# Two attention patterns in one PSUM accumulation, in an encoder layer on eight cores

### What does this kernel compute?

```python
DILATED_PATTERNS = ((128, 1), (512, 4), (2048, 16))
...
    scores = jnp.einsum('brnqhd,brnkhd->brnhqk', qblk, kb).astype(jnp.float32) * scale
    ...
    scores = jnp.where(valid[None, None, :, None, :, :], scores, -jnp.inf)
    m = jnp.max(scores, axis=-1, keepdims=True)
    p = jnp.exp(scores - m)
    s = jnp.sum(p, axis=-1, keepdims=True)
    o = jnp.einsum('brnhqk,brnkhd->brnqhd', p / s, vb.astype(jnp.float32))
    lse = (m + jnp.log(s))[..., 0].transpose(0, 1, 2, 4, 3)
...
    w = jax.nn.softmax(jnp.stack(lses, axis=0), axis=0)
    return jnp.einsum('pbsh,pbshd->bshd', w, jnp.stack(outs, axis=0))
```

### What does the change do?

The groups at distance 4 and at distance 16 are joined. One group now takes two blocks of the second pattern and two of the third, for the 512 queries of one residue modulo 4, in one accumulation in PSUM, so a head has eight groups instead of twelve. For that both patterns use the query order of `q16`; in the second pattern the columns of a piece are four runs (of 32 or 64) instead of one, in the queries, the scores, `PT` and `pnum`, and its masks are stored in that order. `q4` and its copy go. The reciprocal, and the product with it, are taken in four quarters over four blocks instead of one whole. All copies of transposed values are made by DVE.

```diff
-N_GROUPS = 12
+N_GROUPS = 8
...
-    groups = ([(1, [0], 4 * g) for g in range(4)] + [(4, [r], 0) for r in range(4)]
-              + [(16, list(range(4 * g, 4 * g + 4)), 0) for g in range(4)])
+    parts = ([(g, 1, [0], 4 * g) for g in range(4)]
+             + [(4 + r, d, [r] if d == 4 else [r, r + 4, r + 8, r + 12], 0) for r in range(4) for d in (4, 16)])
...
+            blocks.append(dict(group=g, d=d, r=residues[0], pieces=pieces, first=parity == 0 and d < 16,
+                               last=parity == 1 and d != 4,
+                               mask=MASK_SECOND[kinds] if d == 4 else 128 * MASK_ROW.index(kinds)))
...
+def columns(t, p):
+    c0, ncol = p["c0"], p["ncol"]
+    if p["d"] == 4:
+        return t[:].rearrange("p (j m) -> p j m", j=4)[:, :, c0 // 4:(c0 + ncol) // 4]
+    return t[:, c0:c0 + ncol]
+
+def queries(q, q16, p):
+    q0, ncol = p["q0"], p["ncol"]
+    if p["d"] == 1:
+        return q[:, q0:q0 + ncol]
+    if p["d"] == 16:
+        return q16[:, q0:q0 + ncol]
+    r, m0 = q0 // 512, q0 % 512 // 4
+    return q16[:].rearrange("p (j r m) -> p r j m", j=4, r=4)[:, r, :, m0:m0 + ncol // 4]
...
# pool_program
-                    h.tensor_copy(out=q4[:].rearrange("p (r m) -> p r m", r=4),
-                                  in_=qT[hd % 2][:].rearrange("p (m r) -> p r m", r=4)).then_inc(s_q4, 1)
...
# pe_scores
             if b == 8:
-                h.wait_ge(s_q4, hd + 1)
-            if b == 16:
                 h.wait_ge(s_q16, hd + 1)
...
-                m = h.matmul(psc[n % 2][:, c0:c0 + ncol], lhsT=kT[sl][:, k0:k0 + 127 * d + 1:d],
-                             rhs=q[:, q0:q0 + ncol], start=False, stop=last)
+                m = h.matmul(columns(psc[n % 2], p), lhsT=kT[sl][:, k0:k0 + 127 * d + 1:d],
+                             rhs=queries(qT[sl], q16, p), start=False, stop=last)
...
# pe_values
-                h.matmul(pnum[bank][:, cols], lhsT=Vd[hd % 2][:, p["v"], :], rhs=PT[n % NP][:, cols],
-                         start=not odd and k == 0, stop=odd and k == len(block["pieces"]) - 1)
-            h.matmul(pden[bank][:], lhsT=ones[:], rhs=PT[n % NP][:], start=not odd, stop=odd).then_inc(s_pv, 1)
+                h.matmul(columns(num, p), lhsT=Vd[hd % 2][:, p["v"], :], rhs=columns(PT[n % NP], p),
+                         start=block["first"] and k == 0, stop=block["last"] and k == len(block["pieces"]) - 1)
+            h.matmul(den[:], lhsT=ones[:], rhs=PT[n % NP][:], start=block["first"], stop=block["last"]).then_inc(s_pv, 1)
...
# act_program: act_vd and its calls go; the reciprocal
-                if n >= N_BLOCKS + 4 and (n - 4) % N_BLOCKS == 0:
-                    hd = (n - 4) // N_BLOCKS - 1
-                    h.wait_ge(s_aD, 8 * (hd + 1))
-                    h.activation(out=accD[hd % 2][:], in_=accD[hd % 2][:], func=AF.Ln).then_inc(s_lnD, 1)
-                    h.wait_ge(s_lnD, hd + 1)
-                    h.activation(out=accD[hd % 2][:], in_=accD[hd % 2][:], func=AF.Exp, scale=-1.0).then_inc(s_reD, 1)
+                if n >= N_BLOCKS + 4 and (n - 4) % N_BLOCKS < 4:
+                    hd, part = (n - 4) // N_BLOCKS - 1, (n - 4) % N_BLOCKS
+                    cols = slice(512 * part, 512 * part + 512)
+                    h.wait_ge(s_aD, 4 * (hd + 1))
+                    h.activation(out=accD[hd % 2][:, cols], in_=accD[hd % 2][:, cols], func=AF.Ln).then_inc(s_lnD, 1)
+                    h.wait_ge(s_lnD, 4 * hd + part + 1)
+                    h.activation(out=accD[hd % 2][:, cols], in_=accD[hd % 2][:, cols], func=AF.Exp,
+                                 scale=-1.0).then_inc(s_reD, 1)
...
# dve_group
+            vN = aN[:].rearrange("p (m j r) -> p r j m", j=4, r=4)[:, r]
+            vD = aD[:].rearrange("p (m j r) -> p r j m", j=4, r=4)[:, r]
+            h.tensor_tensor(out=vN, in0=pnum[bank][:].rearrange("p (j m) -> p j m", j=4), in1=vN,
+                            op=ALU.add).then_inc(s_aN, 1)
+            h.tensor_tensor(out=vD, in0=pden[bank][:].rearrange("p (j m) -> p j m", j=4), in1=vD,
+                            op=ALU.add).then_inc(s_aD, 1)
```

More of the change, by code:

```diff
@@ L140 @@
 N_BLOCKS = 24
-N_GROUPS = 12
-MASK_ROW = "LLLLabRRRRLabababR"
+N_GROUPS = 8
+MASK_ROW = "LLLLRRRRLabababR"
+MASK_SECOND = {"LabR": 128 * len(MASK_ROW), "abab": 128 * len(MASK_ROW) + 512}
+MASK_COLS = 128 * len(MASK_ROW) + 1024
 def score_blocks():
     blocks = []
-    groups = ([(1, [0], 4 * g) for g in range(4)] + [(4, [r], 0) for r in range(4)]
-              + [(16, list(range(4 * g, 4 * g + 4)), 0) for g in range(4)])
-    for g, (d, residues, j0) in enumerate(groups):
+    parts = ([(g, 1, [0], 4 * g) for g in range(4)]
+             + [(4 + r, d, [r] if d == 4 else [r, r + 4, r + 8, r + 12], 0) for r in range(4) for d in (4, 16)])
+    for g, d, residues, j0 in parts:
         nq = 16 // d
@@ L168, in score_blocks @@
                     kinds += "".join("L" if i == 0 else "R" if i == nq else "b" if j == i else "a" for j in mine)
-            blocks.append(dict(group=g, d=d, r=residues[0], parity=parity, pieces=pieces,
-                               mask=128 * MASK_ROW.index(kinds)))
-    return blocks
+            blocks.append(dict(group=g, d=d, r=residues[0], pieces=pieces, first=parity == 0 and d < 16,
+                               last=parity == 1 and d != 4,
+                               mask=MASK_SECOND[kinds] if d == 4 else 128 * MASK_ROW.index(kinds)))
+    return blocks
+def columns(t, p):
[11 more added lines that the diff above has]
+    return q16[:].rearrange("p (j r m) -> p r j m", j=4, r=4)[:, r, :, m0:m0 + ncol // 4]
 BLOCKS = score_blocks()
@@ L210, in build @@
     rope_d = D("rope", [2, 32, 1024 + NT], F32)
-    masks_d = D("masks", [128, 128 * len(MASK_ROW)], BF16)
+    masks_d = D("masks", [128, MASK_COLS], BF16)
     dft_d = D("dft", [128, 48, 512], BF16)
@@ L298, in build @@
                 gaT = SB(s2, "gaT", [128, NT], BF16)
-                q4 = SB(s2, "q4", [128, NT], BF16)
                 q16 = SB(s2, "q16", [128, NT], BF16)
@@ L303, in build @@
                 accD = SBn(s2, "accD", 2, [128, NT], F32)
-                mk = SB(s2, "mk", [128, 128 * len(MASK_ROW)], BF16)
+                mk = SB(s2, "mk", [128, MASK_COLS], BF16)
                 psc = PSn(s2, "psc", 2, [128, 512], F32)
@@ L366, in build @@
         s_vt = sem("s_vt")
-        s_vdA = sem("s_vdA")
-        s_vdD = sem("s_vdD")
-        s_q4 = sem("s_q4")
+        s_vd = sem("s_vd")
         s_q16 = sem("s_q16")
@@ L667, in pool_program @@
                     if hd >= 1:
-                        h.wait_ge(s_sc, N_BLOCKS * hd - 8)
-                    h.tensor_copy(out=q4[:].rearrange("p (r m) -> p r m", r=4),
-                                  in_=qT[hd % 2][:].rearrange("p (m r) -> p r m", r=4)).then_inc(s_q4, 1)
-                    if hd >= 1:
                         h.wait_ge(s_sc, N_BLOCKS * hd)
@@ L675, in pool_program @@
                 if hd >= 1:
-                    h.wait_ge(s_nD, hd)
+                    h.wait_ge(s_nD, 4 * hd)
                     h.wait_ge(d_ga, 16 * hd)
@@ L797, in pe_vtrans @@
             if n >= 2:
[L798 to L802, removed]
+                h.wait_ge(s_vd, n - 1)
             for j, (vi, k0, d) in enumerate(VT_GROUPS[g]):
@@ L820, in pe_scores @@
                 h.wait_ge(s_pt, n - 1)
-            q = {1: qT[sl], 4: q4, 16: q16}[block["d"]]
             h.matmul(psc[n % 2][:], lhsT=ident[:], rhs=mk[:, block["mask"]:block["mask"] + 512], start=True, stop=False)
             for k, p in enumerate(block["pieces"]):
-                d, k0, q0, c0, ncol = p["d"], p["first_key"], p["q0"], p["c0"], p["ncol"]
+                d, k0 = p["d"], p["first_key"]
                 last = k == len(block["pieces"]) - 1
-                m = h.matmul(psc[n % 2][:, c0:c0 + ncol], lhsT=kT[sl][:, k0:k0 + 127 * d + 1:d],
-                             rhs=q[:, q0:q0 + ncol], start=False, stop=last)
+                m = h.matmul(columns(psc[n % 2], p), lhsT=kT[sl][:, k0:k0 + 127 * d + 1:d],
+                             rhs=queries(qT[sl], q16, p), start=False, stop=last)
                 if last:
@@ L840, in pe_wait_group @@
             else:
-                h.wait_ge(s_aD, 8 * b_hd + b_g - 4 + 1)
+                h.wait_ge(s_aD, 4 * b_hd + b_g - 4 + 1)
         def pe_values(h, hd, b):
@@ L845, in pe_values @@
             block = BLOCKS[b]
-            bank, odd = block["group"] % 2, block["parity"] == 1
+            bank = block["group"] % 2
+            num, den = pnum[bank], pden[bank]
             h.wait_ge(s_pt, n + 1)
             if b == 0:
-                h.wait_ge(s_vdA, 5 * (hd + 1))
-                h.wait_ge(s_vdD, 4 * (hd + 1))
-            if not odd:
+                h.wait_ge(s_vd, N_VT * (hd + 1))
+            if block["first"]:
                 pe_wait_group(h, hd, block["group"])
             for k, p in enumerate(block["pieces"]):
-                cols = slice(p["c0"], p["c0"] + p["ncol"])
```

(55 more changed lines are left out.)

### Where does the old version spend its time?

How to read it: one execution, slowest core, us unless ns; L and a number is a source line. 1 busy time by engine, 2 the same in 40 slices (tenths; PEclk the granted TensorE clock), 3 DMA queues, 4 the chain that set the end, 5 groups by cost and what they waited for, 6 DMA issues and landing times.

```text
span 1643.6 us, 25150 instructions; the slowest of 8 cores (1629.0 to 1643.6 us)
## 1 busy us (share of the span) xinstructions
PE 1503.8 (91%) x7954; PEld 749.4 (46%) x8108; DVE 687.3 (42%) x856; ACT 563.7 (34%) x875; POOL 437.1 (27%) x321
## 2 busy tenths in 40 slices
PE   0999799979999999999999999788888889989999
PEld 0344344434444444444445454365666644434444
DVE  3662242450543333333108783057787743312211
ACT  2441442431544444444232223167777710000000
POOL 2230220220226666656303321023332320100000
PEclk9999899999999999999999999989999999999999
DMA  9686475237542332122763322233223669697665
GB/s 208 193 237 179 106 192 164 65 128 191 125 107 62 72 74 74 54 67 70 153 150 93 93 72 71 68 123 139 92 94 126 205 194 190 113 183 163 165 154 145
DMA packets 113820, 211.87 MB, mean 129 GB/s; under 512 B 10336, under 2 KB 77024, under 8 KB 101856
## 3 DMA queue, kind: packets, MB, share of 16 engines
q1 hardware_dynamic: 91536, 167.79, 33.0%
q0 software_dynamic: 22160, 42.47, 16.8%
HBM read 193.97 MB, written 58.72 MB: 154 GB/s over the span
## 4 chain that ended last, share of the span: by engine, by line
PE 71%; DMA 9%; DVE 8%; ACT 5%; issue 4%; POOL 2%; SPq 0%; ACTq 0%; DVEq 0%; POOLq 0%
PE ps_pacc L722 44%; PE ps_py L907 12%; PE ps_po L891 5%; DMA sb_xq<-x_t 3%; DVE sb_sqb L1035 2%; POOL sb_xacc L594 2%; ACT sb_sqb L923 2%; DMA VS<-sb_ot 2%; DMA sb_xr<-x_own 2%; DVE sb_accN L1163 2%; DVE sb_accD L1165 2%; PE ps_pnum L855 1%; PE ps_pvt L804 1%; PE ps_psc L822 1%; PE ps_psc L826 1%
## 5 line engine op out<-in xcount | busy, mean ns | idle before, releaser
L722 PE MATMUL ps_pacc<-sb_hTa,sb_wbf 128*128 128x512 bf16 x3010 | 681.4, 383 | 19.8 <-ACT sb_ot L969 9.4
L722 PEld LDWEIGHTS ps_pacc<-sb_hTa,sb_wbf 128*128 128x128 bf16 x3072 | 302.1, 98 | 390.3 <-issue 36.6
L907 PE MATMUL ps_py<-sb_wo,sb_mixT 128*128 128x512 bf16 x1003 | 221.8, 380 | 8.2 <-DVE sb_yo L1202 5.3
L722 PE MATMUL ps_pacc<-sb_hTb,sb_wbf 128*128 128x512 bf16 x1002 | 223.5, 380 | 1.2
L907 PEld LDWEIGHTS ps_py<-sb_wo,sb_mixT 128*128 128x128 bf16 x1024 | 100.2, 98 | 129.8 <-issue 10.7
L722 PEld LDWEIGHTS ps_pacc<-sb_hTb,sb_wbf 128*128 128x128 bf16 x1024 | 100.4, 98 | 122.5 <-issue 2.6
L594 POOL TENSOR_TENSOR sb_xacc<-sb_xacc,sb_sqb 128x512 f32<-128x512 f32 x70 | 88.6, 1265 | 183.1 <-DVE sb_sqb L1035 183.0
L1007 ACT ACTIVATE sb_PT<-ps_psc 128x512 bf16<-128x512 f32 x192 | 113.7, 603 | 58.1 <-PE ps_psc L826 57.8
L607 POOL TENSOR_TENSOR sb_ot<-sb_t 32x512 bf16<-32x512 f32 x80 | 100.5, 1256 | 112.1 <-DVE sb_t L1129 111.7
L1202 DVE TENSOR_TENSOR sb_yo<-ps_py,sb_xr 128x512 f32<-128x512 f32 x64 | 44.3, 692 | 185.3 <-DMA sb_xr<-x_own 131.1
L969 ACT CAST sb_ot<-ps_pacc 128x512 bf16<-128x512 f32 x80 | 46.4, 583 | 190.8 <-PE ps_pacc L722 158.2
(11 more groups left out here) (87 smaller groups left out, 1545.1 us busy)
## 6 DMA issues: line engine op xcount, KB each, us to landing
sb_xq<-x_t SPq DMA_DIRECT2D x40, 1024.0 KB, 12.8
sb_wbf<-w_in POOLq DMA_DIRECT2D x32, 1024.0 KB, 11.2
sb_xr<-x_own SPq DMA_DIRECT2D x64, 256.0 KB, 5.2
y<-sb_yo SPq DMA_DIRECT2D x64, 256.0 KB, 3.5
VS<-sb_ot SPq DMA_DIRECT2D x64, 128.0 KB, 6.7
KS<-sb_ot SPq DMA_DIRECT2D x64, 128.0 KB, 1.9
US<-sb_ug SPq DMA_DIRECT2D x64, 128.0 KB, 1.9
sb_vT<-VS SPq DMA_DIRECT2D x8, 1024.0 KB, 5.3
```

What stands on the lines that cost most here:

```text
L722: m = h.matmul(pacc[a][:], lhsT=wbf[sl][:, c, 128 * it.sub:128 * it.sub + 128], rhs=src[:, c, :], start=c == 0, stop=c == 15)
L907: m = h.matmul(py[n % 4][:], lhsT=mixT[:, c, 128 * t:128 * t + 128], rhs=wt[:, c, l0:l0 + 512], start=c == 0, stop=c == 15)
```

### How fast was the old version?

| | us |
|---|---|
| median of the executions | 1647.32 |
| lowest | 1645.64 |
| the profiled execution, its own time | 1645.13 |
| its span in the trace (slowest core) | 1643.6 |
| PE busy in the span | 1503.8 (91%) |
| DVE busy | 687.3 (42%) |
| ACT busy | 563.7 (34%) |
| POOL busy | 437.1 (27%) |
| first and last value matmul (L855) start | 1082.4, 1321.3 |

### What was predicted before the run?

The prediction took TensorE, with gaps, as the attention stage's limit. Bank waits gone gave 10 us and the wait on ScalarE stayed: 1647.3 - 10 = 1637 us, range 1620 to 1652.

### Did it help?

Run time went down by 1.3%.

The changed kernel takes 0.9867 of the time before (95% interval 0.9845 to 0.9888), about 22 us of 1646.5 us; the medians are 1627.24 us against 1646.52 us measured beside it. The medians stand closer together than the ratio, because they include executions in which one die ran at a lower clock, which the ratio leaves out. The profiled execution took 1627.24 us, with a span of 1625.7 us on its slowest core.

What follows compares the result with a forecast made beforehand.

Steps and rivals of the forecast that it cites:

- The place: The change acts in the attention stage alone, eight heads of about 29 us, where TensorE is the limit, with gaps.
- the first mechanism: Attention stage: sixteen adds per head become eight, 9 us less on VectorE, so TensorE's waits for a PSUM bank go.
- what the bank waits are worth: TensorE's idle before the value matmuls, 9.1 us in the 212 us window, counted as gone: 10 us over eight heads.
- the wait on ScalarE should stay: Before the mask matmuls: reciprocal passes of 3.8 to 4.8 us instead of 3.8, one V copy of 1.01 us less; about equal.
- The other side: Second pattern's matmuls: runs of 32 columns halve the rate, costing 28 us, time 1665 us; slower by over 2%: chance 0.04.
- 2% is out of reach: Attention stage: removing both TensorE waits whole would bring 31 us; faster by over 2% was given chance 0.04.

### Why was the prediction right or wrong?

The forecast was 1637 us, 10 us faster than before; measured was a ratio of 0.9867, about 22 us faster. The place and the first mechanism were right: TensorE's waits for a PSUM bank in the attention stage nearly went. The size was under half of what was measured. In what follows a fall is TensorE's granted clock going from 2.4 to 1.2 GHz, and a head is one of the eight attention heads, whose length is compared where the clock did not fall.

**Main cause.** VectorE has eight additions per head instead of sixteen to make out of PSUM, so TensorE hardly waits for a bank. With the joined groups alone the kernel took 0.9911 of the time (0.9886 to 0.9937), about 15 of the 22 us, and a head without a fall took 28.63 us instead of 30.27. The kernel before with half of its additions cut to 32 of 512 columns, and all else as it was, took 0.9914 (0.9885 to 0.9943) and 28.60 us per head. So the additions are enough, and nothing is left over for the rest of the joining, such as the copy of the queries that was dropped.

**The step that failed: what the bank waits are worth.** The forecast took the idle rows of the value matmuls, 9.1 us in 212, for the whole cost, and scaled them to 10 us. The waits were worth about 13 us: 1.64 us in each of eight heads. A wait costs more than its idle row, because a matmul in front of it is counted busy for 0.38 us where the next one would have started after 0.22. The idle time of the weight loads of the same matmuls has it nearly all: on the slowest core 17.4 us before and 3.8 us after, 13.6 us won instead of 8.1.

**The second step that failed: "the wait on ScalarE should stay".** The forecast set the longer passes of the quartered reciprocal against the V copy taken off ScalarE, and found a draw. As a balance of ScalarE's busy time this was nearly right: TensorE's idle time on ScalarE went from 18.1 to 14.8 us, in about twice as many waits. But the two don't weigh the same in the time. One V copy of 1.0 us stood between two exponentials that TensorE was waiting for, right behind the reciprocal. Giving that one to VectorE, with the joined groups in place, took a head without a fall from 28.63 to 28.05 us, about 3.5 us in six heads, and giving VectorE all five copies that ScalarE made took it no further (ratio 0.9869). The stage got shorter by more, 4.4 and 5.0 us, because in both traces the clock also lost 2.4 us less; whether that follows from the copy or is chance stays open. The quarters alone, with the copies still on ScalarE, made the kernel slower, 1.0024 (1.0009 to 1.0039): eight passes took 5.1 us per head where two took 3.8, above the top of the forecast's 3.8 to 4.8. On top of the other two parts they left the time as it was (0.9867 against 0.9869).

**The term that was missing: the clock.** In the kernel before, TensorE waits at the whole reciprocal seven times in the stage, and on each core the granted clock fell behind two or three of these waits, of 2.2 to 2.7 us. The forecast had no such term. With 32 transposes put into that wait, the falls went and the stage was 3.8 us shorter, though the time (0.9997, 0.9977 to 1.0018) doesn't show it. In the changed kernel, whose wait is cut into pieces of under a microsecond in most heads, the stage loses nothing to the clock on six of eight cores.

Together for the stage: 13.1 us of bank waits, 3.5 us for the V copy and 3.8 us for the clock, less 0.5 us that the quarters cost (0.08 us a head), make 19.9 us, and the stage went from 238.7 to 219.0 us, by 19.7. The clock's 3.8 us were measured in another kernel, and one trace stands for each kernel, so that the sum comes out to 0.2 us is luck; that it comes out within 1 or 2 us is not.

**The other side did not come.** Runs of 32 columns in the operands cost nothing. These are the score matmuls behind the reordered queries, two lines before and two after; those over 256 columns all belong to the second pattern (one run before, four of 64 after), and of those over 128 columns a fifth do (four runs of 32 after), the rest to the third.

```profile
L826 PE MATMUL ps_psc<-sb_q,sb_kT 128*128 128x128 bf16 x280 | 34.1, 225 | 0.2
L826 PE MATMUL ps_psc<-sb_q,sb_kT 128*128 128x256 bf16 x84 | 18.6, 276 | 0.0
```

```profile
L839 PE MATMUL ps_psc<-sb_q,sb_kT 128*128 128x128 bf16 x276 | 33.7, 226 | 0.0
L839 PE MATMUL ps_psc<-sb_q,sb_kT 128*128 128x256 bf16 x84 | 18.3, 272 | 0.0
```

From start to start, 512 columns of the second pattern took 0.22 us before and after.

**"2% is out of reach" held, but not for the reason given.** The best ratio was 0.9867. The forecast's bound, 31 us for both waits removed whole, came from the same idle rows that undercount: by an estimate from the traces, 16.9 us of bank waits in the rows of the weight loads, 18.1 us on ScalarE with 0.16 us more for each of 12 waits, and 3.8 us of clock are 41 us, more than the 33 us that 2% would take. It held because most of the wait on ScalarE stayed.

### What carries over to other kernels?

Read what a wait of TensorE costs from the idle time of its weight loads, or from start to start, not from the matmuls' idle row: many short waits were undercounted by two fifths here. Where the clock falls in some turns of a loop and not in others, price a part by the turns in which it didn't: here 5.0 us between two stages were 3.5 us of the part and the rest of the clock. Where one long operation delays a queue, look at what stands right behind it: a small one between two results that others wait for is worth moving, although the engine's total says nothing. Cutting the long operation up is paid for in fixed time per piece, and here that ate what the steadier clock gave back.

### What did the runs show of the hardware that was not expected?

- In the kernel before, the granted clock fell from 2.4 to 1.2 GHz behind the last wait at the reciprocal (2.7 us) on all eight cores, and behind 12 of the other 48 (most of them 2.1 to 2.3 us), not in the same heads on all cores. The length of the wait alone doesn't decide it: with one V copy moved the last wait was 2.9 us, and the clock fell behind it on two of eight cores. With 32 transposes of 1.95 us in the wait it fell behind none.
- What a fall costs depends on the waits around it: the profile's rows miss 1.7 us of clock each time, and a head with a fall took 1.0 us longer before and 1.7 us longer with the V copies moved.
- Eight short passes of ScalarE are dear: a logarithm over 128x512 f32 in SBUF took 0.637 us, a third of the 1.922 us for four times the columns.
- VectorE's additions into views with elements 16 apart were no slower than those with elements 4 apart: 1.08 and 1.05 us against 1.14 and 1.13 us before, and 1.07 and 1.06 us after. Why the narrower step took longer was not tried.
